# Hybrid decoder step on eight cores: norm, attention and turn steps further apart, chunks mixed at stage beginnings, and eleven w_out units loaded during the recurrence

### What does this kernel compute?

```python
def token_mixers(h, st, p, pos0):
    proj = h @ p['w_in']                     # gated conv A, retention B, RWKV-7 C, conformer conv D
    ...
    o_c, new_wkv = wkv7_scan(st_wkv, r4, hs(decay), k4, v4, kk, a4)
    o_c = layernorm_lastdim(o_c, RWKV_GN_EPS).reshape(B, L, G_WIDTH) * p['lnx_g'] + p['lnx_b']
    y_c = (o_c + bonus) * gate               # gate = sigmoid(gl) @ p['g2']
    ...
    return jnp.concatenate([y_a, y_b, y_c, y_d], axis=-1) @ p['w_out'], new_st

def memory_kv(mem, p):
    mn = rmsnorm(mem, p['g_mem'])
    return mn @ p['wk_x'], mn @ p['wv_x']    # 256 memory tokens, 4 heads of 512

def trunk_layer(x, mk, mv, st, p, pos0):
    y, new_st = token_mixers(rmsnorm(x, p['g_mix']), st, p, pos0)
    x = x + y
    x = x + cross_attention(rmsnorm(x, p['g_xa']), mk, mv, p)      # wq_x, softmax over 256, wo_x
    hm = rmsnorm(x, p['g_mlp'])
    x = x + jnp.square(jax.nn.relu(hm @ p['w_up'])) @ p['w_down']  # 2048 -> 8192 -> 2048
    return x, new_st
```

### What was edited?

The change has three parts. Line numbers of the changed kernel are some 15 to 30 higher.

**Early loads.** w_out's units 0 to 10 no longer wait for the end of w_v. SP issues them after the memory's units 6, 8, 10, 33 to 36, 48 and 61 to 63 (`OUT_AT`): three into places free once the recurrence's vectors are made, then, as chunks of the recurrence are scaled, eight into the spent columns of those chunks (4 rows of 256 or 8 rows of 128 columns, so the transfer is in pieces of 1 KB or 512 bytes). Units 11 to 14 take `raw`, 15 to 22 the memory's buffers, 23 to 26 the recurrence's; from 27 on the cycle of 16. To make room, three small operands move elsewhere, and `lora_g2` is loaded later, by ScalarE.

**Steps further apart.** In the norm tail the four groups follow each other every two units instead of every unit. The turns of w_out are three units behind the chunk instead of two. In attention turn q, scores, probs, values and turn o stand 2, 4, 6, 8 and 9 units behind their chunk instead of 2, 3, 5, 6, 7 (1, 2, 4, 5, 6 for the last).

**Mixed chunks.** At the beginning of w_q, w_o and w_up the first units of the second chunk are taken between the first chunk's own.

```diff
-        once_at = [in0 + 6 * T + UK * P * n for n in range(6)] + [in0 + UK * P * n for n in range(2)]
-        by_once = [(v, DEEP + n) for n, v in enumerate(slots(*once_at))]
+        by_idle = [(v, DEEP + 12 + n) for n, v in enumerate(slots(in0 + 18 * T, in0 + 4 * T, OFF_MISC + T))]
+        spent = wk(in0, 18, T)
+        spent_views = [spent[:, r:r + 4, 0:4 * CH] for r in (6, 10, 14, 0)]
+        spent_views += [spent[:, 6:14, t0:t0 + 2 * CH] for t0 in (4 * CH, 6 * CH)] + [spent[:, r:r + 4, 4 * CH:8 * CH] for r in (14, 0)]
+        by_once = [(v, DEEP + n) for n, v in enumerate(spent_views)]
         by_more = [(v, RING + n) for n, v in enumerate(slots(*(OFF_Y + UK * P * n for n in range(8))))]
         by_chunk = [(v, DEEP + 8 + n) for n, v in enumerate(slots(W0, W0 + UK * P, W0 + 2080, W0 + 2080 + UK * P))]
         by_end = [(v, DEEP + n) for n, v in enumerate(slots(W0 + 6176, W0 + 6176 + UK * P))]
-        ONCE = len(by_once)
-        MORE_FROM, CHUNK_FROM = RING + ONCE, RING + ONCE + 8
+        IDLE = len(by_idle)
+        RAW_FROM = IDLE + len(by_once)
+        MORE_FROM, CHUNK_FROM = RAW_FROM + RING, RAW_FROM + RING + 8
...
-            if d < RING:
+            if d < 0:
                 return by_raw[(u - U_K) % RING]
+            if d < IDLE:
+                return by_idle[d]
+            if d < RAW_FROM:
+                return by_once[d - IDLE]
             if d < MORE_FROM:
-                return by_once[d - RING]
+                return by_raw[d - RAW_FROM]
...
-        MEAN_AT, VAR_AT = OUT_EARLY, OUT_EARLY + 2
-        GATE_AT, DONE_AT = (tuple(OUT_EARLY + n for n in at) for at in ((2, 3, 6, 7), (4, 5, 6, 7)))
-        C_READY = DONE_AT[-1] + 1
+        MEAN_AT, VAR_AT, GATE_AT, DONE_AT = (tuple(OUT_EARLY + first + 2 * j for j in range(GT)) for first in (0, 2, 2, 4))
+        C_READY, TRUNK_LOADS = DONE_AT[-1] + 1, OUT_EARLY + 8
...
+        def mixed(chunks, first, second):
+
+            a = [(0, n) for n in range(8)]
+            b = [(1, n) for n in range(8)]
+            return a[:first] + b[:second] + a[first:] + b[second:] + [(c, n) for c in range(2, chunks) for n in range(8)]
+
+        ORDER = {"out": OUT_UNITS, "q": mixed(4, 4, 2), "o": mixed(4, 4, 4), "up": mixed(16, 4, 2),
+                 "down": [(c, n) for c in range(4) for n in range(32)]}
+        for name, u0, _, _ in STAGES:
+            for i, (c, n) in enumerate(ORDER[name]):
+                chunk_end[name, c] = u0 + i
...
-                task(p + (2 if name == "out" and c < 3 else 3), "turn " + g, c)
+                task(p + 3, "turn " + g, c)
         for c in range(4):
             p = chunk_end["q", c]
             task(p, "q token", c)
-            slack = c < 3
-            task(p + 1 + slack, "turn q", c)
-            task(p + 2 + slack, "scores", c)
-            task(p + 4 + slack, "probs", c)
-            task(p + 5 + slack, "values", c)
-            task(p + 6 + slack, "turn o", c)
+            task(p + 2, "turn q", c)
+            task(p + 4, "scores", c)
+            task(p + 6, "probs", c)
+            task(p + 8, "values", c)
+            task(p + 9, "turn o", c)
...
-            for name, c, u0, k_tiles in CHUNKS[4:]:
-                for n in range(k_tiles // KPU):
-                    pe_unit(pe, name, c, u0 + n, n, (0, k_tiles - 1))
-                    for what, i in TASKS.get(u0 + n, ()):
-                        pe_task(pe, what, i)
+            for name, u0, k_tiles, _ in STAGES[1:]:
+                for i, (c, n) in enumerate(ORDER[name]):
+                    pe_unit(pe, name, c, u0 + i, n, (0, k_tiles - 1))
+                    for what, j in TASKS.get(u0 + i, ()):
+                        pe_task(pe, what, j)
...
-                if u == U_OUT + RING:
-                    sp.wait_ge(S("wkv_scaled"), scaled_at(LAST))
+                if u == U_OUT:
+                    sp.wait_ge(S("c_vectors"), GT)
+                if PLACES[u][1] >= DEEP + 12:
+                    sp.wait_ge(raw_count(u)[0], STAGED)
+                for n, i in enumerate((3, 5, LAST)):
+                    if u == U_OUT + IDLE + (0, 4, 5)[n]:
+                        sp.wait_ge(S("wkv_scaled"), scaled_at(i))
...
+            def load_out(n):
+
+                c, kk = OUT_UNITS[n]
+                load(A["w_out"][c * KT // KPU + kk], U_OUT + n)
+
+            OUT_AT = (6, 8, 10, 33, 34, 35, 36, 48, 61, 62, 63)
+            for n in range(F_UNITS):
+                load(A["w_k"][n] if n < K_UNITS else A["w_v"][n - K_UNITS], U_K + n)
+                if n in OUT_AT:
+                    load_out(OUT_AT.index(n))
+            for n in range(RAW_FROM, len(OUT_UNITS)):
+                load_out(n)
+            for name, u0, k_tiles, _ in STAGES[1:]:
+                for i, (c, n) in enumerate(ORDER[name]):
+                    load(A["w_" + name][c * k_tiles // KPU + n], u0 + i)
```

More of the change, by code:

```diff
@@ L369, in program @@
         PLACES = [place(u) for u in range(U_END)]
-        raw_sems = raw_landed + [S(f"raw_more_landed{n}") for n in range(12)]
+        raw_sems = raw_landed + [S(f"raw_more_landed{n}") for n in range(12)] + [S(f"staged{n}") for n in range(3)]
+        STAGED = 32
         HELD_BY, LANDED = [], []
@@ L374, in program, with shaped @@
             HELD_BY.append(earlier[-1] if earlier else None)
-            LANDED.append(16 * (len(earlier) + 1))
+            LANDED.append(16 * (len(earlier) + 1) + (STAGED if PLACES[u][1] >= DEEP + 12 else 0))
         def raw_slot(u):
             return PLACES[u][0]
+        def shaped(x, u):
+            dims = raw_slot(u).shape[1:]
+            if len(dims) == 2:
+                return x.rearrange("p (a b) -> p a b", a=dims[0])
+            return x
         def raw_count(u):
@@ L973, in act_in @@
                 act.wait_ge(S("ret_updates1"), ret(RET_DVE, GT - 1, "y"))
-                for t, n in ((c_wa, "lora_wa"), (c_g2, "lora_g2")):
-                    act.dma_start(t, A[n]).then_inc(S("c_loaded"), 16)
+                act.dma_start(c_wa, A["lora_wa"]).then_inc(S("c_loaded"), 16)
             if u == 68:
@@ L996, in act_in @@
                 act.dma_start(c_v, pt[:, 8:8 + GT, :]).then_inc(S("c_again"), 16)
+                act.wait_ge(S("c_loaded"), 16 * 2)
+                act.dma_start(c_g2, A["lora_g2"]).then_inc(S("c_loaded"), 16)
             if u == 79:
@@ L1478, in with_bonus @@
                     pe.wait_ge(S("c_rk"), i + 1)
-                    nc.tensor.matmul(w_banks[z][:, 1, QW:QW + TO], blk[:, :], c_lo[:, 0, mine1], start=True, stop=True).then_inc(S("c_rks"), 1)
+                    nc.tensor.matmul(w_banks[z][:, 1, QW:QW + TO], blk[:, :], c_rk, start=True, stop=True).then_inc(S("c_rks"), 1)
             wkv_ticks(with_bonus, lambda i: None, 1, lambda tick: pe_mem(pe, tick))
@@ L1655, in pe_tail @@
         def pe_tail(pe, i):
-            if i == MEAN_AT:
+            if i == MEAN_AT[0]:
                 pe.wait_ge(S("norm_src"), 2)
-            if i - VAR_AT in range(GT):
-                j = i - VAR_AT
+            if i in VAR_AT:
+                j = VAR_AT.index(i)
                 pe.wait_ge(S("norm_sq"), base("c", "sq") + j + 1)
@@ L1664, in pe_tail @@
                 nc.tensor.matmul(mp[:, 1, 0:TO], blk[:, :], c_t[:, j, :], start=True, stop=True).then_inc(S("norm_var"), 1)
[L1665 to L1666 removed]
+            if i in MEAN_AT:
+                j = MEAN_AT.index(i)
                 if j:
@@ L1671, in pe_tail @@
                 j = GATE_AT.index(i)
+                if j == 0:
+                    pe.wait_ge(S("c_loaded"), 16 * 3)
                 if j >= 2:
                     pe.wait_ge(S("c_done"), j - 1)
-                nc.tensor.matmul(gate_bank(j), c_g2[:, j * P:(j + 1) * P], c_sg[:, mine1], start=True, stop=True).then_inc(S("c_gate"), 1)
+                nc.tensor.matmul(gate_bank(j), c_g2[:, j * P:(j + 1) * P], c_gate_in[:, 0:TO], start=True, stop=True).then_inc(S("c_gate"), 1)
         def act_tail(act, i):
-            if i - VAR_AT in range(GT):
-                j = i - VAR_AT
+            if i in VAR_AT:
+                j = VAR_AT.index(i)
                 act.wait_ge(S("norm_var"), base("c", "var") + j + 1)
@@ L1693, in dve_tail @@
             V = nc.vector
-            if i - VAR_AT - 1 in range(GT):
-                j = i - VAR_AT - 1
+            if i - 1 in VAR_AT:
+                j = VAR_AT.index(i - 1)
                 dve.wait_ge(S("norm_std"), base("c", "std") + j + 1)
@@ L1748, in program @@
         OUT_UNITS = [(c, n) for c in range(4) for n in (0, 1, 2, 3, 6, 7)] + [(c, n) for c in range(4) for n in (4, 5)]
-        for i, (c, n) in enumerate(OUT_UNITS):
-            chunk_end["out", c] = U_OUT + i
+        def mixed(chunks, first, second):
[7 more added lines that the diff above has]
+                chunk_end[name, c] = u0 + i
         WITH_V = ("out", "o", "down")
@@ L2006, in load_trunk @@
             if i == 4:
-                for n in range(ONCE):
-                    wait_lo(act, U_OUT + RING + n)
```

(11 more changed lines are left out.)

27 lines of the change are left out of this document (13 added, 14 removed).

### What did one profiled run look like?

One profiled execution on the slowest core, in us unless ns is written; L12 is line 12 of the kernel. 1 busy time (PEld: TensorE's weight loads), 2 busy tenths in 40 slices (PEclk: granted clock), 3 DMA queues, 4 the chain that ended last, 5 costly groups with the idle time before them and its releaser, 6 DMA issues.

```text
span 1288.2 us, 23099 instructions; the slowest of 8 cores (1276.8 to 1288.2 us)
## 1 busy us (share of the span) xinstructions
PE 1206.1 (94%) x9365; PEld 913.4 (71%) x9365; DVE 870.8 (68%) x1458; ACT 626.8 (49%) x808; POOL 4.0 (0%) x10
## 2 busy tenths in 40 slices
PE   5998999899999999999999878888999999998997
PEld 5998999898989999987887444445555555444544
DVE  5795434434365766656666777767999988777886
ACT  4502112214251433333334665557888877666765
POOL 0000000000000000000000000000000000000000
PEclk9999999999999999999999999999999999999999
DMA  8837445534197644444449999979999999999996
GB/s 261 283 119 227 144 136 164 148 102 149 41 312 212 190 148 136 129 131 133 135 133 327 307 311 285 349 244 335 322 328 340 329 327 337 336 330 326 341 332 217
DMA packets 101853, 304.51 MB, mean 236 GB/s; under 512 B 13134, under 2 KB 30062, under 8 KB 101234
## 3 DMA queue, kind: packets, MB, share of 16 engines
q1 hardware_dynamic: 80080, 277.61, 66.3%
q10 hardware_dynamic: 21668, 25.43, 6.9%
HBM read 293.67 MB, written 9.33 MB: 235 GB/s over the span
## 4 chain that ended last, share of the span: by engine, by line
PE 58%; DMA 24%; DVE 10%; ACT 4%; issue 2%; SPq 1%; ACTq 0%; DVEq 0%
PE gp L1902 16%; PE gp L2219 11%; DMA work<-in_w_down 10%; PE gp L2234 5%; DMA raw<-in_w_down 5%; DVE lo L394 4%; DMA raw<-in_w_in 4%; PE mp L1221 4%; PE gp L1204 4%; PE gp L1221 3%; PE mp L1204 3%; DMA work<-in_w_up 3%; ACT hi L2130 3%; PE mp L1390 2%; PE gp L1390 2%
## 5 line engine op out<-in xcount | busy, mean ns | idle before, releaser
L394 DVE TENSOR_TENSOR lo<-work,hi 128x1024 fp32r<-128x1024 f32 x267 | 322.5, 1223 | 68.9 <-ACT hi L2130 65.0
L2130 ACT ACTIVATE hi<-raw 128x1024 fp32r<-128x1024 f32 x183 | 193.6, 1059 | 344.3 <-DMA raw<-in_w_in 83.2
L2130 ACT ACTIVATE hi<-work 128x1024 fp32r<-128x1024 f32 x267 | 279.8, 1058 | 98.3 <-DMA work<-in_w_down 40.1
L1902 PE MATMUL gp<-hi,own_parts 128*65 128x512 f32 x832 | 264.1, 399 | 11.1 <-DVE lo L394 8.2
L394 DVE TENSOR_TENSOR lo<-raw,hi 128x1024 fp32r<-128x1024 f32 x183 | 222.4, 1220 | 55.0 <-ACT hi L2130 52.6
L2219 PE MATMUL gp<-x_parts,hi 128*128 128x260 f32 x1088 | 199.7, 285 | 2.9 <-DVE lo L394 2.9
L1902 PE MATMUL gp<-hi,hidden_parts 128*65 128x512 f32 x512 | 163.3, 400 | 12.5 <-DVE lo L394 11.6
L1902 PEld LDWEIGHTS gp<-hi,own_parts 128*65 128x65 f32 x832 | 108.9, 137 | 91.8 <-issue 14.5
L2219 PEld LDWEIGHTS gp<-x_parts,hi 128*128 128x128 f32 x1088 | 168.3, 189 | 5.7 <-issue 2.8
L1902 PE MATMUL gp<-lo,own_parts 128*65 128x512 f32 x416 | 164.4, 395 | 0.0
L2219 PE MATMUL gp<-x_parts,lo 128*128 128x260 f32 x544 | 153.9, 283 | 0.0
(11 more groups left out here) (375 smaller groups left out, 1597.6 us busy)
## 6 DMA issues: line engine op xcount, KB each, us to landing
work<-in_w_up SPq DMA_DIRECT2D x96, 512.0 KB, 14.3
work<-in_w_down SPq DMA_DIRECT2D x96, 512.0 KB, 18.9
raw<-in_w_in SPq DMA_DIRECT2D x79, 512.0 KB, 5.9
raw<-in_w_v SPq DMA_DIRECT2D x32, 512.0 KB, 3.7
raw<-in_w_up SPq DMA_DIRECT2D x32, 512.0 KB, 14.9
raw<-in_w_down SPq DMA_DIRECT2D x32, 512.0 KB, 19.2
raw<-in_w_k SPq DMA_DIRECT2D x29, 512.0 KB, 4.6
work<-in_w_out SPq DMA_DIRECT2D x24, 512.0 KB, 11.2
```

What stands on the lines that cost most here:

```text
L394: nc.vector.tensor_tensor(lo[:, u % RING, :], raw_slot(u), hi[:, u % RING, :].bitcast(F32), ALU.subtract).then_inc(lo_made, 1)
L1902: last = nc.tensor.matmul(bank, x[:, k, :], y[:, s, w], start=a, stop=b)
L2130: nc.scalar.activation(hi[:, u % RING, :], raw_slot(u), ACT.Copy).then_inc(hi_ready, 1)
```

### What were the times without the change?

| what | us |
|---|---|
| three runs | 1289.92, 1291.80 (median), 1365.04 |
| the profiled execution | 1289.94 |
| its span, slowest core (6) | 1288.2 |
| spans of the eight cores | 1276.8 to 1288.2 |
| TensorE busy on core 6 | 1206.1 (94%) |
| VectorE, ScalarE busy | 870.8 (68%), 626.8 (49%) |
| moved on core 6 | 304.51 MB, mean 236 GB/s |

### What was predicted before the run?

Transfers were taken to bound the last 400 us, so time lost is where they pause for free places. 1289.9 - 2.4 - 7.3 + 0.5 = 1280.7, rounded to 1280 us, range 1270 to 1290.

### Faster or slower?

The edit saved 1.1% of the run time.

| what | before | after |
|---|---|---|
| median, us | 1290.86 (1289.73 to 1365.04, 4 runs) | 1277.11 (1276.20 to 1279.16, 4 runs) |
| ratio | | 0.9887, 95% interval 0.9848 to 0.9926 |
| the profiled execution, us | 1289.94 | 1279.16 |
| its span, slowest core | 1288.2 (core 6) | 1277.4 (core 5) |
| spans of the eight cores | 1276.8 to 1288.2 | 1264.5 to 1277.4 |

Without it the median before is 1289.92 us, and the change gains 12.8 us (the ratio, 0.9887, says 1.1%). On two later occasions the same pair of kernels gave 0.9935 and 0.9916, a smaller gain, though the intervals overlap.

A forecast was written before the change was run, and what follows sets the result against it.

The forecast's parts named there:

- The end is therefore the start of w_up plus a constant: Final w_up and w_down stream: 256 units at 1.58 us, 404 us, follow w_up's first issue, so removed idle transfer time counts.
- the hole at 725 to 735: Transfer pause on core 6, DMA share 0.76; claimed to close as norm-tail gaps go, gaining 2.4 us.
- the one before w_up: Transfer pause from 845 to 865 us on core 6, DMA share 0.62; 7.3 of its 7.6 us claimed to close.
- the attention: Gaps before scores and values and part of the last turn's wait go: 10.5 us of TensorE time, counted in full.
- The norm tail: Groups every two units raise TensorE's busy time from 11.90 to about 14.9 of 16 us, 3 us; only the first gap stays.
- I take the head start as 0 us: Early w_out loads' lead over the later transfers: claimed gone from about 720 us, worth 0, bounds 0 and 6.3 us.
- The rule of places: A transfer is issued only into a free place, one of 16 in the cycle, freed when its unit is split.
- The cost in the recurrence: Early units ahead of the last w_v units land 2 us later each; 0 to 1 us lost, taken as 0.5.
- A: Rival: VectorE bounds w_o's residual parts, half of the 7.6 us pause before w_up stays; 1284 to 1288 us, chance 0.22.
- B: Rival: the early loads' lead survives the norm tail, 4 units or 6.3 us more; 1274 us or 1272, chance 0.13.
- C: Rival: cores share memory bandwidth, so closing pauses everywhere slows core 6's transfers; 1283 to 1286 us, chance 0.08.
- D: Rival: early units landing in over 7 us delay w_v's unit 62 in the recurrence; 1283 to 1318 us, chance 0.07.

The follow-up runs named there:

- the order alone: Changed kernel without its early loads, with steps apart and mixed chunks kept; two runs, ratios to the kernel before 0.9924 and 0.9938.
- e2: Kernel before with the early loads alone, its old steps and chunk order kept; ratio to the kernel before 0.9999, mean span 1284.2 us.
- f1: Changed kernel without its early loads, second run, on one chip with f0; ratio to the kernel before 0.9938, mean span 1273.2 us.
- f0: Changed kernel itself, nothing altered, profiled a third time; ratio to the kernel before 0.9916, mean span 1272.2 us.

### Why was the prediction right, and where it was off?

**The bound.** "The end is therefore the start of w_up plus a constant" is shown from 178.2 down to 164.2 us: the constant stays at 420.7 to 423.7 us over twelve profiles, a scatter of 3 us that hides anything smaller. The chain of core 5 still runs through the stream, with eight units at 11.07 us of TensorE and a transfer before the last matmuls, as in the earlier trace rows:

```profile
755.39 27.34 DMA work<-in_w_q
...
913.08 11.07 PE gp L1930 x48
...
1233.49 18.64 DMA work<-in_w_down
1254.52 15.66 PE gp L1930 x66
```

**The order.** I took 2.4 us for the hole at 725 to 735 and 7.3 us for the one before w_up, 9.7 together; the order alone gives 9.8 and 10.6 us to the end and 10.6 us in the mean span. Right, and by the mechanism named: TensorE's idle time from 90 to 150 us falls from 6.7 to 0.9 us, the idle transfer time of the second hole from 11.1 to 3.8. But I read the hole on core 6, 7.6 us, and left 0.3 of it; by the median of the cores it was larger and a third of it stays. Within it: the attention, 10.5 us of TensorE time forecast, is worth 7.3 us of w_up's issue; what is left are 1.22 us at the last turn, as forecast (about 1.1), and small waits at the probabilities, which were not. The norm tail, 3 us of TensorE time, is worth 3.0 us of issue; its busy time went to 13.85 of 16 us, not to 14.9:

```profile
711.00:727.00 16.00, 13.85 (x70) 8.71 (x69) 10.80 (x18) 10.30 (x15) 0.00 (x0) 1.00 0.75 231
```

I had said that "only the first gap" has a reason to stay; two waits for ScalarE stay too. The mixing of w_q, given a 2.53 us gap to cover, does halve it (1.27 us at 765.07), but that is worth nothing in the end.

**The step that failed: "I take the head start as 0 us".** It is not 0, though it is small. The rule of places that I used is right: units 27 to 30 wait for the raw places (SP's issues pause from 696 to 713 us), and w_q's first unit is not issued earlier. With the order of before this is the whole story, and e2 shows no gain. But I weighed the two parts one at a time. I had written that in w_q's beginning "TensorE there can run only as far ahead as the transfers", which is the order's limit, not the change's: the early units bring the transfers ahead of TensorE just there, the late w_q unit of f1 is gone, and w_up is issued at 164.3 us instead of 166.9 and 167.7. How much time that is, the transfers themselves tell best. Up to the first w_out product f0 has moved 116.7 MB and f1 115.0 (medians of the cores, windows added up): 1.7 MB or three units ahead, 5.1 us at 333 GB/s, of the four units and 6.3 us that I gave as the upper bound. In the 570 us after it the DMA engines idle 8.6 us in f0 and 4.8 in f1 (14.8 before); some 4 us of f0's are the new pause in the norm tail. So 3.8 of the 5.1 us are paid back and 1.3 us are left, between the 0.7 us of the mean spans and the 3.3 us of the one pair of profiles. The same account gives the whole change 14.8 - 8.7 + 5.4 (1.8 MB) = 11.5 us, beside 11.3 in the mean spans.

**The cost in the recurrence**, taken as 0.5 us, is nil: from SP's first w_v issue to the first w_out product the median of the cores is 171.1 us in f0 and in f1. The three units beside the last w_v units land in 4.5 to 7.9 us; this is the trace's answer for them on core 5:

```profile
L2187 SPq DMA_DIRECT2D work<-in_w_out x3: 550/551/552, 660.8 to 663.3; - x3
...
DMA to landing us min/median/max: 4.5/6.5/7.9
```

My estimate of 5.7 us from the store of conv_d_s was near: 6.5, and the two w_v units between them took 5.2 and 7.1. ScalarE's splits of the last two w_v units follow TensorE and not a transfer:

```profile
668.13 1.06 ACT L2157 ACTIVATE hi<-raw 128x1024 fp32r<-128x1024 f32 x1 [2.91 <-PE gp L1239]
...
672.20 1.06 ACT L2157 ACTIVATE hi<-raw 128x1024 fp32r<-128x1024 f32 x1 [2.66 <-PE gp L1239]
```

**The rivals.** A (half of the hole stays, 1284 to 1288) did not come in time: 7.3 of 11.1 us closed. But 3.8 us stay, as many as A had left on core 6. B gave 6.3 us for the surviving head start; 1 to 3 us of it came. C (the closed holes are paid for elsewhere) did not come: the stream's rate is 328 to 335 GB/s with most of the hole closed, as before, and the constant is unchanged. The Trainium skill, page HBM Reference, section Specifications (TRN2), gives about 358 GB/s as the share of each core with both streaming; the steady 335 GB/s of the last 262 us stay 6% below that figure, and the sums here go by the measured one. D, slower, was to decide once an early unit took over 7 us to land; on core 5 the longest of the three took 7.9 us and nothing was lost, so there was more slack than the 7 us of that condition.

**What I said would show it.** w_up's issue near 857: 856.14. No gap over 0.5 us before scores and values: one, of 0.67. New idle at 709 to 713: it is there, longer (709 to 720). A lower share ahead of 688 us: 0.50 from 660 to 688 instead of 0.61. A share of 0.95 everywhere from 722 us: no, 0.83 from 845 to 865. That is a pause after 735 us, which I had named as a sign of being wrong; what it refutes is the size of the closed hole and not the path.

**The sum.** Forecast were 2.4 + 7.3 - 0.5 + 0 = 9.2 us of gain, 9.9 after rounding to 1280. Measured are 10.6 (order) + 0.7 (early loads) + 0 (recurrence) = 11.3 us in the mean spans; since both terms are differences of the same three means, their sum is no check of its own. The number came out near in part by luck: the pause that stays before w_up and the larger hole of the median core work in opposite directions, and neither was in the sum.

### What carries over to other kernels?

When transfers set the pace at the end, look for the last place where they pause, and ask what frees the buffers they wait for: a stall of another engine counts nearly in full there and not at all behind it (5.6 us of extra work: 4.0 to 5.1 us in w_q, nothing in w_up). Price two parts of a change together as well as apart: the head start moved w_up's issue by 0.3 us with the old order and by 3 us with the new one, although only about 1 us of that shows as time. Once the pause is nearly closed, an earlier issue buys less than its length (3 us earlier, 1.4 us of time in the mean spans and none in the profiles). And do not size a step of 1 to 3 us by one profile of each kernel, when the other executions, adjusted for what disturbs them, can be averaged.

### What did the runs show of the hardware?

Transfers of 512 KB into spent columns, in rows of 1 KB or 512 bytes, landed about as fast as those of whole 4 KB rows beside them: on core 5 one in 512-byte rows took 4.8 us at 595 us and the w_v unit issued behind it 4.9; the three among the last w_v units took 4.5 to 7.9 us and the two w_v units between them 5.2 and 7.1. (The median of all w_v units is 3.9 us.) The Trainium skill, page DMA: Bandwidth & Descriptors, section Specifications, names 512 bytes as the smallest transfer that runs at line rate; these rows agree, since no piece is smaller and none is clearly slower than its neighbours.

Some cores of a chip, always an even number in an execution, ran the same kernel at a granted clock of 0.81 in the early part of w_in beside others at 1.00; in f0 they are cores 6 and 7. Core 5 and core 6 of f0, the first with 88 matmuls in the window and the second with 77:

```profile
core 5: us, PE busy (x) PEld busy (x) DVE busy (x) ACT busy (x) POOL busy (x), PEclk, DMA share, GB/s
...
40.00:50.00 10.00, 10.00 (x88) 9.72 (x87) 7.14 (x17) 4.57 (x10) 0.00 (x0) 1.00 1.01 338
```

```profile
core 6: us, PE busy (x) PEld busy (x) DVE busy (x) ACT busy (x) POOL busy (x), PEclk, DMA share, GB/s
...
40.00:50.00 10.00, 10.00 (x77) 10.00 (x77) 7.33 (x17) 5.16 (x12) 0.00 (x0) 0.81 0.99 341
```

The transfers are the same, TensorE is not: both engines are busy all the time, and one does fewer products. 0.81 is neither of the two levels, 1.2 and 2.4 GHz, but every row of that core from 20 to 120 us shows it, after 0.99 in the first 20 us, in which TensorE was busy for half the time; from 200 us on it has 0.98 to 1.00. Since the slowest core sets the time, such cores go with a time of the kernel before of about 1300 us instead of 1291. What makes a core one of them stays open.
